# Prompt queries, scores and first search go half by half in the head, and three modulation blocks move there

## The chip, the cores and the metric

The kernel runs on one core of one Trainium2 chip. Its engines are TensorE (matmuls into PSUM), VectorE, ScalarE, GpSimd and SyncE (SP), each with its own stream of instructions; they meet at semaphores. Transfers from DRAM are issued by SP (weights) and by GpSimd (gathered rows) and share 16 DMA engines. The metric is the device time of one execution in microseconds; lower is better.

## The reference

Two trunk layers over a prompt (128 tokens) and a sample (256 tokens), width 1024, all in float32. Each layer first mixes tokens (four parallel mixers between one input and one output projection), then looks up experts. Scale, shift and gate of each half come from a modulation vector of six parts, made from a condition vector and `w_mod`.

```
def trunk_layer(x, mods, P, l, ctx):
    sh1, sc1, g1, sh2, sc2, g2 = mods
    h = rmsnorm(x, P['norm1'][l]) * (1 + sc1) + sh1
    mix, new = token_mix(h, P, l, ctx)          # conv | latent attention | retention | pooling
    x = x + g1 * mix
    h = rmsnorm(x, P['norm2'][l]) * (1 + sc2) + sh2
    x = x + g2 * peer(h, ...)
    return x, new

def peer(h, w_q, subkeys, u_tab, v_tab):         # 8 heads, 2 x 128 keys, 16 picks a head, 16384 experts
    q = (xt @ w_q).reshape(T, 8, 2, 64)
    s = einsum('thpd,hpnd->thpn', q, subkeys)
    s1, i1 = top_k(s[:, :, 0], 16); s2, i2 = top_k(s[:, :, 1], 16)
    cand = s1[..., :, None] + s2[..., None, :]   # 256 sums a head
    top_s, sel = top_k(cand, 16)
    eidx = ...                                   # i1 * 128 + i2 of the chosen ones
    gates = softmax(top_s)
    a = einsum('td,thkd->thk', x, u_tab[eidx])
    return einsum('thk,thkd->td', gates * gelu(a), v_tab[eidx])
```

Each token thus needs 128 rows of `u_tab` and 128 rows of `v_tab`, 4 KB each, gathered by number.

## The kernel before

**Tiles.** The tokens are cut in six tiles of 128, `t` = 0 to 5: tile 0 is the prompt and tiles 1, 2 the sample in layer 0; tile 3 is the prompt and 4, 5 the sample in layer 1 (`TILES`). A group `m` is the prompt or the sample of a layer: m = 0 is the prompt in layer 0, m = 1 the sample in layer 0.

**Rows.** Per tile GpSimd issues 128 gathers of U (`ubuf`, 8 slots) and 128 of V (`vbuf`, 7 slots), each 128 rows of 4 KB, one for each token (`fetch_u`, `fetch_v`, L2246). In its queue the first four U come alone, and from then on each U is followed by the V that is four picks behind. VectorE multiplies a U row with the normalised tokens held in two PSUM banks (`h2_bank`) and sums (L2189); ScalarE applies gelu to four sums, VectorE multiplies by the gates, and the V rows are added up on TensorE, through a diagonal matrix of coefficients (`diag`, `ysum`, L1276), or on VectorE (L2182). Four picks are a group: 32 groups a tile.

**The work beside the rows.** While a tile's rows run, the engines work on what the next tiles need: projection (`in`), mixers (`mla`, `ret`, `conv`, `pool`), output projection (`out`), second norm (`ln`, 2), query projection (`q`), scores (`score`) and search (`topk`). Each stage is cut in beats; `schedule()` writes one order of all beats that TensorE, ScalarE and VectorE each follow, every one with its own part of a beat. For the beats beside rows, `along(t, work)` deals them into the gaps between the 32 groups by the planner's costs (`loads`): it fills each gap up to a level and takes the lowest level at which all work fits ahead of the last two groups. The same costs decide how many rows of each group go to VectorE (`VECTOR_SHARE`).

**Head.** Ahead of the first gather lie the modulation blocks of layer 0, the prompt's projection and mixers, its output projection, norm, queries, scores and the first search. The search of tile 0 is in three parts: heads 0 and 1, heads 2 and 3, heads 4 to 7 (`SEARCHED`); a gather waits for the part that its pick belongs to (`picked_ready`). A part has 19 beats on VectorE: five that find the best 16 of each half (L2058 to L2066), one that makes the candidate sums, five that find the best 16 of these, then the softmax argument (L2094), which ScalarE exponentiates (L1645, beat 12 on ScalarE), and the lookups that end in the expert numbers `eidx` (L2122). VectorE's last beat waits for ScalarE's exponential.

**Prompt queries.** `w_q` has two column halves; half b holds heads 4b to 4b + 3. The order before is: half 0 (`qw` 0, L1217), half 1 (`qw` 1), each with a copy out of PSUM (L1606), then the turn of half 0 and of half 1 (`qt`, transposes L1227 and copies L1613), then all four score banks (L1257, copies L1635) and the search. Score banks 0 and 1 belong to heads 0 to 3.

**Modulation.** A block `(l, j)` is 512 of the 6144 columns of `w_mod[l]`, 4 transfers of 512 KB: `modrow` is the product (L915) with its copy to a row `mrow` (L1356), `modcol` turns the row into columns (L928, added to the bias in L1772). Blocks (0, 0) to (0, 9) are in the head; (0, 10) and (0, 11), the second gate, stand at the end of tile 0's work, and layer 1's twelve in tile 1's.

**Weights.** All weights come in blocks of 512 columns, four quarters each, in the order of use. SP issues a quarter as soon as its slot is free. In the head there are 20 slots: the ring of six and the not yet used row buffers. From the block after the head's last on there are the six of the ring. The first sample projection block and half of the second fill these six while the head still runs.

Of the kernel before, what the change touches and what calls it, by code (L numbers as in the profile page):

```python
# [52 lines left out]
IN_HEAD = 2  # L53
GATE_BEAT = 11
IN_FIRST = 1
IN_SECOND, IN_THIRD = 3, 6
# [18 lines left out]
SEARCHED = [[(0, 2), (2, 4), (4, 8)]] + [[(0, 4), (4, 8)]] * 5  # L75

# [27 lines left out]
def beats(stage):  # L104
# [19 lines left out]
    if kind == "score":  # L124
        return [(4, [("s", a[0], b) for b in range(4)])]
# [37 lines left out]
    if nt == 1:  # L163
        return [(5.2, [("qw", m, b)]) for b in range(2)] + [(1.7, [("qt", m, b)]) for b in range(2)]
# [191 lines left out]

def rows_of(m):

    return [(("ln", 2, t), 2) for t in TILES[m]]
# [14 lines left out]
def schedule():  # L374
# [66 lines left out]
    order += along(0, late + mixers(1) + queries(1) + search(1, 1, 1) + plain(mod_stages(0, range(10, 12)) + [("gatey", 0)]))  # L441
    order += along(1, plain([("finish", 0)] + choose(1)[2:] + choose(2) + mod_stages(1, range(12))
# [74 lines left out]
def hybrid_step(nc, a, c, outs):  # L517
# [20 lines left out]
    with ExitStack() as ctx:  # L538
# [346 lines left out]
        def _(pe):  # L885
# [319 lines left out]
            def query(m):  # L1205
# [3 lines left out]
                if len(TILES[m]) == 1:  # L1209
                    for b in range(2):  # L1210
                        key = ("qw", m, b)
                        n = block("peer_w_q", LAYER[m], key)
                        pe.wait_ge(bank_free[slot(*key)], use(*key))
                        for k in range(DC):
                            if k % 2 == 0:
                                pe.wait_ge(*landed(n, k))
                            mm = pe.matmul(psum[slot(*key)][:, 0:512], hT[:, k, span(TILES[m])], quarter(n, k, slice(0, 512)), start=(k == 0), stop=(k == DC - 1))  # L1217
                            if k in LAST_OF_QUARTER:
                                mm.then_inc(w_used, 1)
                        mm.then_inc(bank_filled[slot(*key)], 1)  # L1220
                        yield
                    for b in range(2):
                        key = ("qt", m, b)
                        pe.wait_ge(query_row_ready, nth("query_row", (m, b)))
                        pe.wait_ge(bank_free[slot(*key)], use(*key))
                        for i in range(4):
                            mm = pe.transpose(psum[slot(*key)][:, P * i:P * i + P], query_row[b][:, P * i:P * i + P], ident[:, :])  # L1227
# [18 lines left out]
            def score(t):  # L1246
# [3 lines left out]
                for b in range(4):  # L1250
                    pe.wait_ge(bank_free[slot("s", t, b)], use("s", t, b))
                    ps = psum[slot("s", t, b)]
                    for i in range(4):

                        h, g = 4 * (b // 2) + i, HD * (b % 2)
                        pe.wait_ge(qp_ready, nth("qp", (m, h)))
# [1094 lines left out]
```

## Time and profile before

| what | value |
|---|---|
| median of 3 runs (lowest, highest) | 2517.97 us (2517.7, 2520.21) |
| the profiled execution: its time, its span | 2520.76 us, 2519.0 us |
| busy share of the span: TensorE, VectorE, ScalarE, GpSimd | 75%, 67%, 22%, 61% |
| mean granted TensorE clock, as a share of full speed | 0.903 |
| moved | 939.90 MB, mean 373 GB/s |
| of it by GpSimd's queue (rows), by SP's queue (weights) | 809.28 MB, 127.39 MB |
| chain that ended last, by engine | VectorE 28%, DMA 27%, TensorE 19%, GpSimd 11% |

The shares are averages over stages with different limits. TensorE's busy time is modelled and is not a measure of its peak. The profile has one line for each kind of instruction with the line of the kernel (L2189) and the tiles it writes and reads (`ubuf<-ubuf,h_bank`); in the views by time, the first column is the start in microseconds from the span's start, the second the length, and the brackets hold the idle time of that engine ahead of it and what ended it.

### The profile page before, as it was taken

Reading aid. Unit: us, or ns where it says so; the run is one execution under the profiler, and the core shown is the slowest. Engines: PE = TensorE matmul, PEld = TensorE weight load, DVE = VectorE, ACT = ScalarE, POOL = GpSimd, SP = SyncE. Lnnn points to the kernel's source line nnn. Section 1 sums busy time; section 2 is a strip of 40 time slices with the busy share of each in tenths; the row PEclk is TensorE's granted clock in tenths of the full one; section 3 lists DMA queues with packets and bytes.
Section 4 is the critical chain, followed back from the end, with each engine's and each line's share of the span. In section 5 each row is a group of like instructions: output and inputs, shape, how many; then the busy total and the mean of one; then the engine's idle time right before and its main releaser. Section 6 shows DMA issues by size and latency. Waiting matters only on the chain.

```text
span 2519.0 us, 19520 instructions
## 1 busy us (share of the span) xinstructions
PE 1897.6 (75%) x5234; PEld 841.1 (33%) x5234; DVE 1690.5 (67%) x3772; ACT 558.3 (22%) x1378; POOL 1526.6 (61%) x1562
## 2 busy tenths in 40 slices
PE   7879888786777665696777778687677777777776
PEld 2434444442232222243332334345333223222222
DVE  0338786875999455567879667685978886554444
ACT  2422233221122002212322212422222111111111
POOL 2006565666777444666766755575677777677774
PEclk9879988898999767898888898898899999999999
DMA  9919988999999999999999999799999999999997
GB/s 339 364 45 389 404 333 291 358 382 405 409 409 409 399 373 362 360 378 406 373 406 406 379 395 407 274 368 342 374 409 409 409 409 409 396 410 409 409 410 303
DMA packets 299044, 939.90 MB, mean 373 GB/s; under 512 B 33765, under 2 KB 47433, under 8 KB 298937
## 3 DMA queue, kind: packets, MB, share of 16 engines
q0 software_dynamic: 222496, 809.28, 82.3%
q1 hardware_dynamic: 74376, 127.39, 13.8%
q10 hardware_dynamic: 2064, 2.00, 0.2%
q8 instruction: 44, 0.72, 0.1%
q14 instruction: 64, 0.52, 0.1%
HBM read 936.55 MB, written 2.00 MB: 373 GB/s over the span
## 4 chain that ended last, share of the span: by engine, by line
DVE 28%; DMA 27%; PE 19%; POOL 11%; issue 7%; ACT 4%; SPq 1%; DVEq 0%; ACTq 0%
DVE ubuf L2189 13%; DMA vbuf<-in_peer_v_dram,eidx 11%; PE ysum L1276 7%; DMA ubuf<-in_peer_u_dram,eidx 7%; POOL ubuf L2246 5%; POOL vbuf L2246 5%; DMA wring<-in_w_mod_dram 4%; DMA wring<-in_w_in_dram 3%; PE bank L976 3%; DVE acc L2182 3%; PE bank L1240 2%; PE bank L1199 1%; DVE scratch L2060 1%; ACT hT L1399 1%; DVE scratch L2062 1%
## 5 line engine op out<-in xcount | busy, mean ns | idle before, releaser
L1276 PE MATMUL ysum<-vbuf,diag 128*128 128x512 f32 x2364 | 1192.9, 642 | 336.8 <-DMA vbuf<-in_peer_v_dram,eidx 185.1
L2189 DVE CUSTOM_DVE_ANT_0 ubuf<-ubuf,h_bank 128x1024 f32<-128x1024 f32 x768 | 907.1, 1218 | 301.4 <-DMA ubuf<-in_peer_u_dram,eidx 285.1
L2246 POOL DMA_INDIRECT vbuf<-in_peer_v_dram,eidx x768 | 761.2, 991 | 513.1 <-PE ysum L1276 295.1
L2246 POOL DMA_INDIRECT ubuf<-in_peer_u_dram,eidx x768 | 752.1, 979 | 428.0 <-issue 197.6
L1276 PEld LDWEIGHTS ysum<-vbuf,diag 128*128 128x128 f32 x2364 | 445.4, 202 | 1037.6 <-issue 543.7
L1663 ACT ACTIVATE act_dot<-dot 128x4 f32<-128x4 f32 x192 | 39.4, 205 | 1160.3 <-DVE dot L2189 1158.2
L2182 DVE SCALAR_TENSOR_TENSOR acc<-vbuf,coef,acc 128x1024 f32<-128x1024 f32 x171 | 219.4, 1283 | 65.7 <-DMA vbuf<-in_peer_v_dram,eidx 54.9
L1674 ACT ACTIVATE diag<-ident,coef 128x128 f32<-128x128 f32 x591 | 201.6, 393 | 223.9 <-DVE coef L2194 169.0
L976 PE MATMUL bank<-wring,hT 128*128 128x512 f32 (+1 forms) x424 | 192.4, 605 | 31.1 <-DMA wring<-in_w_in_dram 21.6
L976 PEld LDWEIGHTS bank<-wring,hT 128*128 128x128 f32 x424 | 82.9, 199 | 135.0 <-issue 92.0
L915 PE MATMUL bank<-wring,cond 128*32 128x512 f32 x256 | 70.7, 788 | 43.0 <-DMA wring<-in_w_mod_dram 43.0
L2194 DVE TENSOR_TENSOR coef<-act_dot,gates 128x4 f32<-128x4 f32 x192 | 31.1, 162 | 100.0 <-ACT act_dot L1663 99.9
L1199 PE MATMUL bank<-wring,hT 128*128 128x512 f32 x184 | 81.6, 596 | 0.6 <-DMA wring<-in_w_out_dram 0.6
L1240 PE MATMUL bank<-hT,wring 128*128 128x256 f32 x256 | 63.1, 407 | 19.3 <-ACTq L1405 10.2
L2058 DVE MAX8 scratch<-scratch 128x8 f32<-128x128 f32 (+1 forms) x144 | 36.8, 323 | 44.9 <-ACTq L1638 44.2
L2189 DVE DVE_READ_ACCUMULATOR2_ANT dot<- 128x1 f32 x768 | 63.5, 83 | 0.0
L1772 DVE TENSOR_TENSOR modc<-bank,cols 128x8 f32<-128x8 f32 x21 | 3.5, 166 | 88.9 <-PE bank L928 88.9
L1240 PEld LDWEIGHTS bank<-hT,wring 128*128 128x128 f32 x256 | 52.1, 206 | 31.3 <-DMA wring<-in_peer_w_q_dram 10.7
L1663 ACT ACT_TABLE_LOAD x40 | 51.3, 1283 | 23.2 <-DVE dot L2189 17.7
L1199 PEld LDWEIGHTS bank<-wring,hT 128*128 128x128 f32 x184 | 35.3, 193 | 44.9 <-issue 43.4
L2060 DVE FIND_INDEX8 scratch<-scratch 128x8 uint32<-128x128 f32 (+1 forms) x144 | 44.6, 329 | 0.0
L2066 DVE FIND_INDEX8 scratch<-scratch 128x8 uint32<-128x128 f32 (+1 forms) x144 | 44.6, 329 | 0.0
(295 smaller groups left out, 1306.8 us busy)
## 6 DMA issues: line engine op xcount, KB each, us to landing
wring<-in_w_mod_dram SPq DMA_DIRECT2D x68, 512.0 KB, 15.4
wring<-in_w_in_dram SPq DMA_DIRECT2D x40, 512.0 KB, 12.5
wring<-in_w_out_dram SPq DMA_DIRECT2D x30, 512.0 KB, 11.6
ubuf<-in_peer_u_dram,eidx POOLq DMA_INDIRECT x768, 10.2
vbuf<-in_peer_v_dram,eidx POOLq DMA_INDIRECT x768, 10.2
wring<-in_peer_w_q_dram SPq DMA_DIRECT2D x24, 512.0 KB, 11.2
ubuf<-in_w_mod_dram SPq DMA_DIRECT2D x16, 512.0 KB, 11.6
wring<-in_w_in_dram SPq DMA_DIRECT2D x28, 256.0 KB, 12.4
```

What stands on the lines that cost most here:

```text
L915: mm = pe.matmul(ps[g:g + 32, :], cond[:, 2 * k:2 * k + 32], quarter(n, k, slice(0, 512)), start=(k < 4), stop=(k >= 4))
L976: mm = pe.matmul(ps[:, 0:width], hT[:, k, span([t])], quarter(n, k, slice(0, width)), start=(k == 0), stop=(k == DC - 1))
L1199: mm = pe.matmul(ps[:, :], yT[:, k, cc], quarter(n, k, slice(0, 512)), start=(k == 0), stop=(k == DC - 1))
L1240: mm = pe.matmul(ps[:, 0:T], quarter(n, k, slice(P * i, P * i + P)), hT[:, k, span(TILES[m])], start=(k == 0), stop=(k == DC - 1))
L1276: mm = pe.matmul(ysum[:, b, :], diag[:, (n - 1) % DIAGS, :], vbuf[:, pick % V_SLOTS, 512 * b:512 * b + 512], start=first and r == rows[0], ...
L1663: act.activation(act_dot[:, :], dot[:, :], ACT.Gelu_apprx_tanh).then_inc(gelu_done, 1)
L1674: act.activation(diag[:, (n - 1) % DIAGS, :], ident[:, :], ACT.Copy, scale=coef[:, i % 2, r:r + 1]).then_inc(diag_built, 1)
L2060: each(lambda k: dve.max_index(idx[k][:, 0:8], vals[k][:, 0:8], src[k]))
L2066: each(lambda k: dve.max_index(idx[k][:, 8:16], vals[k][:, 8:16], src[k]))
L2182: dve.scalar_tensor_tensor(out=acc[:, :], in0=vbuf[:, n % V_SLOTS, :], scalar=coef[:, i % 2, r:r + 1], in1=acc[:, :], op0=ALU.mult, op1=AL ...
L2189: dve.tensor_tensor_reduce(ubuf[:, n % U_SLOTS, :], ubuf[:, n % U_SLOTS, :], h2_bank[:, :, :].rearrange("p b n -> p (b n)"), 1.0, 0.0, ALU ...
L2246: pool.indirect_dma_start(buf[:, n % slots, :], None, rows, bass.IndirectOffsetOnAxis(eidx[:, t % 2, p:p + 1], 0))\
```

## The change

The head's end is written out beat by beat in a new function, `head_end`. The prompt's first query half is turned, and its two score banks made, ahead of the second query half; the search of heads 0 and 1 stands behind the first two score banks. Modulation blocks (0, 10), (0, 11) and (1, 0) are moved into the head: two rows beside the second norm, and the third between the two query halves. Their rows live in `vbuf`'s first slot (`mrow`), as those of the head before. The second norm's token copies and the sample's first norm come later on ScalarE. The first two beats of the sample projection, which stood ahead of the first rows, follow them; four beats of the second search part go ahead of the rows instead. GpSimd gets two waits: its first U gather for the last head block's product (the second query half), and its first V gather for the last modulation column.

```diff
-IN_HEAD = 2
-GATE_BEAT = 11
+SEARCH_AHEAD = 4
 IN_FIRST = 1
-IN_SECOND, IN_THIRD = 3, 6
+IN_SECOND, IN_THIRD = 5, 6
+HEAD_MODS = [(0, 10), (0, 11), (1, 0)]
...
+SCORED = [[(0, 1), (2, 3)]] + [[(0, 1, 2, 3)]] * 5
+QUERY_PARTS = {0: [("qw", 0), ("qt", 0), ("qw", 1), ("qt", 1)], 2: [("qw", 0), ("qw", 1), ("qt", 0), ("qt", 1)]}
...
+def head_end():
+
+    def one(kind, *a):
+        return [((kind, *a[:-1]), a[-1])]
+
+    picking = [(("topk", 0, 0), i) for i in range(len(beats(("topk", 0, 0))))]
+    got = one('out', 0, 0) + one('out', 0, 1) + one('out', 0, 2) + one('modrow', 0, 10, 0) + one('ln', 2, 0, 0) + one('modrow', 0, 11, 0)
+    got += one('ln', 2, 0, 1) + one('modcol', 0, 10, 0) + one('modcol', 0, 11, 0) + one('ln', 1, 2, 0) + one('q', 0, 0) + one('q', 0, 1)
+    got += one('score', 0, 0) + one('ln', 1, 2, 1) + one('modrow', 1, 0, 0) + one('q', 0, 2) + one('q', 0, 3) + picking[0:13] + one('score', 0, 1)
+    got += one('ln', 2, 0, 2) + one('ln', 1, 1, 0) + one('ln', 1, 1, 1) + picking[13:19] + one('modcol', 1, 0, 0)
+    return got
...
-    order += queries(0) + [(("score", 0), 0)] + rows_of(0)
+    order += head_end()
     project = [beat for _, beat in beats_of([("in", 1)])]
-    picking = plain([("topk", 0, 0)])
-    beside = [beat for _, beat in beats_of([("ln", 1, 1), ("ln", 1, 2)])]
-    beside += picking[:GATE_BEAT] + project[:IN_HEAD // 2] + picking[GATE_BEAT:] + project[IN_HEAD // 2:IN_HEAD]
-    late, rest = [], project[IN_HEAD:]
+    order += plain([("topk", 0, 1)])[:SEARCH_AHEAD]
+    late, rest = [], project
     for g, n in (1, IN_SECOND), (2, IN_THIRD):
         picking = plain([("topk", 0, g)])
+        if g == 1:
+            picking = picking[SEARCH_AHEAD:]
         for k in range(n):
             late += [rest.pop(0)] + picking[len(picking) * k // n:len(picking) * (k + 1) // n]
     late += rest
-    order += beside
-    order += along(0, late + mixers(1) + queries(1) + search(1, 1, 1) + plain(mod_stages(0, range(10, 12)) + [("gatey", 0)]))
-    order += along(1, plain([("finish", 0)] + choose(1)[2:] + choose(2) + mod_stages(1, range(12))
+    order += along(0, late + mixers(1) + queries(1) + search(1, 1, 1) + plain([("gatey", 0)]))
+    order += along(1, plain([("finish", 0)] + choose(1)[2:] + choose(2) + mod_stages(1, range(1, 12))
...
-            home = vbuf[:, 0, :] if l == 0 and j < 10 else hT[:, 0:4, :].rearrange("p f n -> p (f n)")
+            home = vbuf[:, 0, :] if l == 0 or (l, j) in HEAD_MODS else hT[:, 0:4, :].rearrange("p f n -> p (f n)")
...
             def fetch_v(n):
                 held = n - V_SLOTS
+                if n == 0:
+                    key = ("modcol", *HEAD_MODS[-1])
+                    pool.wait_ge(bank_filled[slot(*key)], use(*key))
...
             for n in range(total):
+                if n == 0:
+                    key = BLOCKS[head_blocks - 1][3]
+                    pool.wait_ge(bank_filled[slot(*key)], use(*key))
```

The query and score functions of TensorE and ScalarE run the same instructions as before, now in the order of `QUERY_PARTS` and `SCORED`.

## Rows read from the trace of the kernel before

**Rows 1.** The page, part 2: GB/s in 40 equal slices of the span.

```profile
GB/s 339 364 45 389 404 333 291 358 382 405 409 409 409 399 373 362 360 378 406 373 406 406 379 395 407 274 368 342 374 409 409 409 409 409 396 410 409 409 410 303
```

**Rows 2.** Stretches: length, busy of PE, PEld, DVE, ACT, POOL, clock, DMA share, GB/s.

```profile
186.90:300.00 113.10, 105.47 (x261) 47.36 (x260) 91.00 (x265) 30.17 (x63) 69.57 (x72) 0.99 1.01 389
300.00:560.00 260.00, 200.19 (x706) 115.62 (x704) 194.69 (x413) 74.44 (x172) 158.03 (x153) 0.88 0.91 343
560.00:615.00 55.00, 39.90 (x120) 16.63 (x120) 38.55 (x69) 9.76 (x24) 31.95 (x33) 0.88 1.03 405
615.00:800.00 185.00, 138.49 (x310) 53.93 (x311) 163.72 (x483) 35.24 (x100) 139.35 (x147) 0.95 1.03 409
800.00:1000.00 200.00, 128.93 (x409) 46.43 (x408) 111.05 (x194) 27.61 (x66) 90.60 (x93) 0.72 1.01 380
```

**Rows 3.** The chain that ended last, in the head: start us, us, what.

```profile
127.18 13.92 PE bank L1199 x32
...
149.60 9.65 PE h_bank L1217 x16
159.25 6.88 PE bank L1217 x16
...
195.06 10.57 DMA wring<-in_w_in_dram
```

**Rows 4.** Instructions in order of time, first search and first gathers.

```profile
170.37 0.87 DVE L2058 MAX8 scratch<-scratch 128x8 f32<-128x128 f32 x4 [25.18 <-ACTq L1638]
...
180.99 0.19 DVE L2094 TENSOR_TENSOR scratch<-scratch,stat 128x32 f32<-128x32 f32 x1
...
184.02 16.37 PE L976 MATMUL bank<-wring,hT 128*128 128x416 f32 x38 [2.43 <-ACTq L1405]
...
186.41 0.19 DVE L2122 TENSOR_TENSOR eidx<-scratch 128x32 uint32<-128x32 f32 x1
186.88 1.00 POOL L2246 DMA_INDIRECT ubuf<-in_peer_u_dram,eidx  x1 [144.27 <-DVE eidx L2122]
...
193.17 0.94 POOL L2246 DMA_INDIRECT vbuf<-in_peer_v_dram,eidx  x1 [0.31 <-issue]
...
199.88 1.22 DVE L2189 CUSTOM_DVE_ANT_0 ubuf<-ubuf,h_bank 128x1024 f32<-128x1024 f32 x1 [4.74 <-ACT h_bank L1683]
```

**Rows 5.** Instructions in order of time: modulation work, and SP's issues.

```profile
103.25 1.93 PE L915 MATMUL bank<-ubuf,cond 128*32 128x512 f32 x16
...
105.33 0.60 ACT L1356 ACTIVATE vbuf<-bank 128x512 f32<-128x512 f32 x1 [1.39 <-PE bank L915]
...
106.07 1.02 PE L928 MATMUL bank<-pair_sum,vbuf 128*128 128x2 f32 x8 [0.90 <-issue]
...
110.83 2.90 SPq L849 DMA_DIRECT2D vbuf<-in_peer_w_q_dram  x2
...
117.97 1.87 PE L928 MATMUL h_bank<-pair_sum,vbuf 128*128 128x2 f32 x8
...
135.97 4.39 SPq L849 DMA_DIRECT2D wring<-in_w_in_dram  x6
```

**Rows 6.** Stretches of two microseconds round TensorE's pauses, columns as in Rows 2.

```profile
112.00:114.00 2.00, 2.00 (x21) 0.86 (x20) 1.23 (x5) 0.75 (x1) 0.00 (x0) 0.94 1.06 406
142.00:144.00 2.00, 0.00 (x0) 0.00 (x0) 1.88 (x3) 0.00 (x0) 0.00 (x0) 1.00 1.03 371
144.00:146.00 2.00, 0.75 (x4) 0.75 (x5) 0.92 (x2) 0.20 (x1) 0.00 (x0) 0.62 0.86 331
154.00:156.00 2.00, 2.00 (x5) 0.91 (x4) 0.00 (x0) 0.00 (x0) 0.00 (x0) 0.82 0.00 0
```

**Rows 7.** The page, part 6: issues of the modulation weights.

```profile
wring<-in_w_mod_dram SPq DMA_DIRECT2D x68, 512.0 KB, 15.4
```

**Rows 8.** The chain that ended last, end of tile 0's rows.

```profile
569.58 11.26 DMA wring<-in_w_mod_dram
```

**Rows 9.** Instructions of ScalarE in order of time, tile 1's tokens placed.

```profile
619.21 1.10 ACT L1683 ACTIVATE h_bank<-h 128x512 f32<-128x512 f32 x2
```

More of the change, by code:

```diff
@@ L124, in beats @@
     if kind == "score":
-        return [(4, [("s", a[0], b) for b in range(4)])]
+        return [(4 / len(half), [("s", a[0], b) for b in half]) for half in SCORED[a[0]]]
     if kind == "topk":
@@ L163, in beats @@
     if nt == 1:
-        return [(5.2, [("qw", m, b)]) for b in range(2)] + [(1.7, [("qt", m, b)]) for b in range(2)]
+        return [(5.2 if kind == "qw" else 1.7, [(kind, m, b)]) for kind, b in QUERY_PARTS[m]]
     return [(1.7 * nt, [("qp", m, h)]) for h in range(PEER_H)]
@@ L1209, in query @@
                 if len(TILES[m]) == 1:
[L1210 to L1227, printed above, removed]
+                    for kind, b in QUERY_PARTS[m]:
+                        key = (kind, m, b)
+                        if kind == "qw":
+                            n = block("peer_w_q", LAYER[m], key)
+                            pe.wait_ge(bank_free[slot(*key)], use(*key))
+                            for k in range(DC):
+                                if k % 2 == 0:
+                                    pe.wait_ge(*landed(n, k))
+                                mm = pe.matmul(psum[slot(*key)][:, 0:512], hT[:, k, span(TILES[m])], quarter(n, k, slice(0, 512)), start=(k == 0), stop=(k == DC - 1))
+                                if k in LAST_OF_QUARTER:
+                                    mm.then_inc(w_used, 1)
+                        else:
+                            pe.wait_ge(query_row_ready, nth("query_row", (m, b)))
+                            pe.wait_ge(bank_free[slot(*key)], use(*key))
+                            for i in range(4):
+                                mm = pe.transpose(psum[slot(*key)][:, P * i:P * i + P], query_row[b][:, P * i:P * i + P], ident[:, :])
                         mm.then_inc(bank_filled[slot(*key)], 1)
@@ L1249, in score @@
                 pe.wait_ge(sk_ready, nth("sk", LAYER[m]))
[L1250 to L1256, printed above, removed]
-                        mm = pe.matmul(ps[:, P * i:P * i + P], qpT[g:g + HD, h, cc], skT[g:g + HD, h, :], start=True, stop=True)
-                    mm.then_inc(bank_filled[slot("s", t, b)], 1)
+                for half in SCORED[t]:
+                    for b in half:
+                        pe.wait_ge(bank_free[slot("s", t, b)], use("s", t, b))
+                        ps = psum[slot("s", t, b)]
+                        for i in range(4):
+                            h, g = 4 * (b // 2) + i, HD * (b % 2)
+                            pe.wait_ge(qp_ready, nth("qp", (m, h)))
+                            mm = pe.matmul(ps[:, P * i:P * i + P], qpT[g:g + HD, h, cc], skT[g:g + HD, h, :], start=True, stop=True)
+                        mm.then_inc(bank_filled[slot("s", t, b)], 1)
+                    yield
             def gatey(t):
@@ L1632, in score @@
                     act.wait_ge(cache_stored, 32 * (LAYER[M_OF[t]] + 1))
-                for b in range(4):
-                    act.wait_ge(bank_filled[slot("s", t, b)], use("s", t, b))
-                    act.activation(s_sb[:, 512 * b:512 * b + 512], psum[slot("s", t, b)][:, 0:512], ACT.Copy)\
-                       .then_inc(bank_free[slot("s", t, b)], 1)
-                    act.wait_ge(bank_free[slot("s", t, b)], use("s", t, b) + 1)
-                    act.sem_inc(scores_ready, 1)
+                for half in SCORED[t]:
+                    for b in half:
+                        act.wait_ge(bank_filled[slot("s", t, b)], use("s", t, b))
+                        act.activation(s_sb[:, 512 * b:512 * b + 512], psum[slot("s", t, b)][:, 0:512], ACT.Copy)\
+                           .then_inc(bank_free[slot("s", t, b)], 1)
+                        act.wait_ge(bank_free[slot("s", t, b)], use("s", t, b) + 1)
+                        act.sem_inc(scores_ready, 1)
+                    yield
             def topk(t, g):
```

24 lines of the change are left out of this document (11 added, 13 removed).

## The prediction

> **What bounds the kernel now.** I read the rate over the span first, then stretches of it, then the chain of waits and the instructions in order of time round the start of the gathers. The rate line [rows 1] is to be read for its holes: the plateau is 409 GB/s, and the one deep hole is the third slice (126 to 189 us), 45 GB/s: the head waits there for the first search. At the plateau a stretch costs its bytes and nothing else. The stretches [rows 2] say where that holds. From 186.9 to 300 the transfers are busy all the time (389 GB/s with the ramp in it). From 300 to 560, the sample mixers and queries beside tile 0's rows, the rate is 343: (409 - 343)/409 x 260 = 42 us of transfer time are lost there, so the chain of small work sets the pace. From 560 on it is 405, 409 and 380, with a DMA share of 1.01 or more: transfers again, up to tile 2.
>
> In the head the chain [rows 3] goes through the prompt's output projection (to 141.10), the first query half (149.60, 9.65 us) and the second (159.25, 6.88 us). The instructions in order [rows 4] then show the search starting at 170.37, the expert numbers at 186.41, the first gather at 186.88 with GpSimd having waited 144 us for them, the first V gather at 193.17 and the first row product at 199.88. So the path that opens the gathers is both query halves, both turns, all scores, and one search of two heads.
>
> **The change, part by part.**
>
> *Queries and scores by halves.* Heads 0 to 3 need only the first query half. Before, the search starts 170.37 - 166.13 = 4.24 us after the second half ends. In that time the first half's turn is already done; alone it must be waited for, one PSUM copy more, 0.60 us (the length of such a copy in [rows 5]). I call it 4.84. What the first half itself costs depends on the clock: 9.65 us as it ran, 6.88 if it runs like the second.
>
> *The clock.* TensorE stops at 141.10; the granted clock is still 1.00 at 142 to 144, 0.62 at 144 to 146, and back only in 154 to 156 (0.82) [rows 6]: the first query half ran mostly at 1.2 GHz. In the new order two modulation rows (1.93 us each [rows 5]) fill 141.10 to 144.96, the transposes follow at 145.25 as before, and two modulation columns (1.02 to 1.87 each [rows 5]) fill 147.2 to between 149.2 and 150.9; hT is ready at 149.6. Little is left of the two pauses; at the longer price the query half starts 1.3 us late. Against it: at 112 to 114, in a stretch of just such modulation work with pauses, the clock was on its way down (0.94) [rows 6]. I take 2.4 GHz, so 6.88, and keep 9.65 as the other end. The Trainium skill, "TensorE: Matmul & The Clock Gate", Part 1, says that the array's default is the throttled state and that activity releases it; the fall at 144 after TensorE stopped agrees. By that rule alone the idle-free order keeps the query half at 6.88; a sum without it would be 2.8 us worse.
>
> *First gather.* 149.60 + 6.88 + 4.84 = 161.3 for the search's start; its own steps to the first gather took 186.88 - 170.37 = 16.5 and are not interrupted on VectorE in the new order. That gives 177.8, against 186.88: **-9.0 us** (at 1.2 GHz 180.6, -6.3). The two modulation rows stand ahead of the transposes on TensorE: 3.86 us in a pause of 4.15, so nothing; at half speed they would end near 148.8, 3.6 us late.
>
> *The new waits of GpSimd.* Behind them stand all gathers, U and V, on one queue. The first U waits for the second query half: scores end near 160, then eight transposes (at most 2), a modulation row (1.93) and 9.65 at worst, 174, before 177.8. The first V waits for the last modulation column. ScalarE stands in the search's exponential until the argument is there, 10.6 us into the search (180.99 - 170.37), at 172; then come the exponential, four PSUM copies, one normalised tile, some 6 to 7 us, then TensorE's transposes and the column, 3 to 4: 181 to 183. The first V is due 193.17 - 186.88 = 6.3 us after the first U, at 184.1. Covered, by 1 to 3 us; if the cover goes, five U rows go out and the rest waits microsecond for microsecond. The Trainium skill, "SBUF — State Buffer", section "SBUF: two separate sides", warns that GpSimd's DMA issue is shut out while VectorE runs an operation in a two-port mode. That would hold the first gathers behind the four search steps that now follow. The trace disagrees for this mix: from 186.9 to 300 VectorE is busy 91.0 of 113.1 us and the rate stands [rows 2]; the sum has no term for it.
>
> *The weight queue.* The three blocks are 4 x 512 KB each [rows 7], 2.10 MB. SP's last head issue before is at 110.83, the next at 135.97 [rows 5], and the transfers lie idle from about 146 to 187. The blocks fall into this: the first two at 104 to 113 in the slots that the query blocks had, the query blocks behind them as out's weights are used, up to 141, landed by about 147 and needed at 149.6 (first half, asked first) and 163. The sample projection's first six quarters move from 135.97 to about 165 because they wait for the second query half's slots; they land by 175 and are used from 182. Cost: nothing. If a block did come late, its 5.1 us would be on the path.
>
> *What the later stages lose.* Blocks 10 and 11 of layer 0 stood at the end of tile 0, where the chain shows TensorE standing 11.26 us for one of them [rows 8] in a stretch at 405 GB/s. 4.19 MB at 409 GB/s are **-10.3 us** (bounds: 0, if the mixers now spread into those groups and the chain sets them too; -11.3, the wait seen). Block 0 of layer 1 goes from tile 1, at 409 up to 800 us: **-5.1 us** (0 to -5.5, at the 380 after 800).
>
> *Sample projection behind the first rows.* Two steps, 32 of the 38 matmuls that take 16.37 us from 184.02 [rows 4], 13.8 us. Now they start when the second sample tile's hT is ready, about 182, beside the first row products and not ahead of them: the same time as before. Rows of the first group then fill TensorE's wait of 10.57 us for projection weights [rows 3]. I take 0; bounds +13.8 (the steps hold the rows up) and -10.6 (the wait is wholly used). The planner's gaps of tile 0 gain two projection steps and lose two modulation rows and columns, near enough the same TensorE work, and four search steps of VectorE.
>
> **Sum.** -9.0 - 10.3 - 5.1 = -24.4 us. The profiled execution took 2520.76 (span 2519.0 and 1.8 round it): 2496.4. The median shown is 2517.97, 2.8 lower: **2493.6**.
>
> **The rivals.** (a) *Half of it*: the clock stays low (-6.3), and the end of tile 0 is set by the chain of work, so that the two blocks give nothing there; -6.3 - 5.1 = -11.4, 2506.6. For it: 42 us of lost transfers up to 560. Against: 405 GB/s in just the stretch that loses the blocks. (b) *More*: the rows use the projection's weight wait and VectorE's lead, some -8 on top, 2486. For it: VectorE is nearly full behind 199.88. Against: the transfers are too. (c) *The gathers don't open earlier than the last modulation column lets them*: a column at 190, 6 us after the first V is due, returns 6: 2500. The margin above speaks against it. (d) *Slower*: the projection is now on the row path. Its 13.8 us and the 10.6 of weights, asked for while rows already fill the transfers, come in tile 0, whose pace from 300 on is the chain's; the two blocks give nothing back. -9.0 - 5.1 + 24.4 = +10.3, 2528. It decides if the first row matmuls come more than 9 us later after the first gather than before, and tile 1's start (619.21 before [rows 9]) does not move forward. Against it: the stretch to 300 is bound by bytes, and these are the same. (e) *Nothing*: new vector shares and gaps in tile 0 return it all.
>
> **How the numbers follow.** The forecast 52%, with 2486 to 2502 as its own range; (a) 15%, (b) 9%, (c) 7%, (d) 12%, (e) 5%. About 5 us (0.2%) is what a measurement of this kernel can tell from no change. Faster: 52 + 15 + 9 + 7 = 83%; same 5%; slower 12%. The range holds the forecast, (a), (b) and (c) with some scatter: 2480 to 2512; (d), (e) and the far tails are left out.
>
> **What would show it.** First gather near 178 (181 at the lower clock); the granted clock 1.00 through the first query half; no wait of GpSimd at the first V gather; the rate at the plateau from 185 on; tile 1's h2 copies near 600, tile 2's another 5 us earlier in relation, and all after that shifted by 24 without change. A start of tile 1 later than 612 would make the middle term wrong; a first gather at 186 the first.

## The result, and the profile after

The changed kernel took 2507.88 us (median), the kernel before 2519.39 on the same chip: ratio 0.9951, 95% interval 0.9937 to 0.9964, so 12.3 us gained by that ratio. The forecast was 24.4, and 2507.88 us is above the 2493.6 named, though inside the range. The profiled execution took 2511.5 us, 3.6 over its median. Line numbers after are some 14 higher than before: the query product L1217 is now L1232, the row product L2189 is L2203, the gathers L2246 are L2260.

The head, instructions in order of time, after (answers to [rows 3, 4]):

```profile
148.10 8.83 PE L1232 MATMUL bank<-vbuf,hT 128*128 128x512 f32 x16 [1.13 <-ACTq L1419]
...
162.84 0.87 DVE L2072 MAX8 scratch<-scratch 128x8 f32<-128x128 f32 x4 [15.59 <-ACTq L1651]
...
173.47 0.19 DVE L2108 TENSOR_TENSOR scratch<-scratch,stat 128x32 f32<-128x32 f32 x1
...
179.95 1.00 POOL L2260 DMA_INDIRECT ubuf<-in_peer_u_dram,eidx  x1 [137.04 <-DVE eidx L2136]
...
185.65 13.66 PE L990 MATMUL bank<-wring,hT 128*128 128x416 f32 x32 [1.88 <-ACTq L1419]
186.26 0.94 POOL L2260 DMA_INDIRECT vbuf<-in_peer_v_dram,eidx  x1 [0.30 <-issue]
...
188.25 1.22 DVE L2203 CUSTOM_DVE_ANT_0 ubuf<-ubuf,h_bank 128x1024 f32<-128x1024 f32 x1
```

To be seen: the first gather comes 6.9 us earlier (186.88 before), the first V gather has no wait but its own issue (0.30), the first row product comes 11.6 us earlier (199.88 before), with the projection beside it. One execution stands on each side here. Over all profiles the first gather comes at 183.7 to 186.9 in the five kernels with the old head (before, e1, e6, e9, e10) and at 175.5 to 180.0 in the five whose head is the change's up to it (the change, e3, e5, e14, e15): 7.7 us earlier on average.

Stretches of two microseconds at the first query half, after (columns as in [rows 2]; answers to [rows 6]):

```profile
146.00:148.00 2.00, 0.98 (x9) 0.89 (x8) 0.33 (x2) 1.97 (x6) 0.00 (x0) 1.00 0.00 0
148.00:150.00 2.00, 1.90 (x4) 0.90 (x5) 0.00 (x0) 1.16 (x2) 0.00 (x0) 0.80 0.00 0
150.00:152.00 2.00, 2.00 (x3) 0.78 (x3) 0.00 (x0) 0.00 (x0) 0.00 (x0) 0.50 0.00 0
152.00:154.00 2.00, 2.00 (x5) 0.90 (x4) 0.00 (x0) 0.00 (x0) 0.00 (x0) 0.85 0.00 0
```

The granted clock fell to its lower level (0.50, 1.2 GHz) in the first query half, which took 8.83 us instead of 6.88.

Tile 0 in three stretches cut at the same events (first gather, the retention mixer's start, the scores of tile 1, tile 1's tokens placed), first before:

```profile
186.90:302.00 115.10, 107.47 (x266) 47.95 (x264) 91.00 (x265) 30.17 (x63) 71.26 (x73) 0.99 1.01 389
302.00:523.00 221.00, 170.56 (x610) 101.70 (x610) 161.40 (x292) 65.80 (x151) 129.34 (x123) 0.87 0.89 332
523.00:619.20 96.20, 70.78 (x220) 31.32 (x220) 73.54 (x193) 19.49 (x50) 62.23 (x64) 0.89 1.03 406
```

and after:

```profile
180.00:309.40 129.40, 114.17 (x281) 51.59 (x281) 102.00 (x277) 33.42 (x71) 78.78 (x81) 0.93 1.00 381
309.40:529.30 219.90, 169.62 (x606) 100.61 (x605) 152.70 (x280) 64.46 (x146) 128.54 (x123) 0.86 0.89 329
529.30:613.30 84.00, 61.15 (x172) 28.96 (x172) 73.12 (x191) 19.11 (x50) 52.90 (x55) 0.88 0.96 362
```

Read the last row of each, the tail behind the scores. Before, it runs at 406 GB/s with transfers always busy. After, its bytes are fewer (84.0 x 362 = 30.4 MB against 39.1; GpSimd has nine instructions fewer there, and the gate blocks are gone), and at 409 GB/s they would need 74.3 us; it takes 84.0. VectorE's work in it is no less (73.1 of 84.0). The first stretch holds more of VectorE than before (102.0 us against 91.0, 277 instructions against 265), and the mixers' stretch less (152.7 against 161.4, 280 against 292): one group of rows. So a group is done earlier, but the mixers' stretch does one fewer, and the tail still has as many as before.

Tile 1 starts at 613.28 (619.21 in [rows 9]): 5.9 us earlier where 19.3 were forecast. Tile 1 itself takes 399.1 us against 406.6, 7.5 less where 5.1 were forecast. The head gave 6.9 of 9.0. From tile 2's start (1012.36, before 1025.81) to the end the executions took 1499.1 and 1495.0 us; over all twenty profiles that remainder ranges from 1490.9 to 1500.4, for kernels of both kinds, and nothing is read from it here. So the loss lies inside tile 0, and on VectorE a wait stands out. VectorE's waits from 500 to 560, before:

```profile
DVE coef L2194 <- ACT act_dot L1663: 13.4, 4, 9.0
DVE scratch L2058 <- ACTq L1638: 3.4, 1, 3.4
```

and after:

```profile
DVE scratch L2072 <- ACTq L1651: 14.4, 1, 14.4
DVE coef L2208 <- ACT act_dot L1677: 13.0, 2, 8.5
```

The search's first step (L2058, now L2072) waits for tile 1's scores: 3.4 us before, 14.4 after.

### The profile page after: what moved, and what is told of

Same layout as the page of the kernel before. It is cut to its first block, busy times and chain, and to the rows that moved or that the text cites. A ratio compares the mean times of both kernels' runs of the same rounds, so it can differ in the third digit from the quotient of the medians.

```text
span 2509.7 us, 19519 instructions
## 1 busy us (share of the span) xinstructions
PE 1908.9 (76%) x5234; PEld 843.7 (34%) x5234; DVE 1689.6 (67%) x3772; ACT 559.7 (22%) x1378; POOL 1523.5 (61%) x1562
## 4 chain that ended last, share of the span: by engine, by line
DVE 28%; DMA 27%; PE 18%; POOL 11%; issue 8%; ACT 4%; SPq 0%; DVEq 0%; ACTq 0%; POOLq 0%
DVE ubuf L2203 13%; DMA vbuf<-in_peer_v_dram,eidx 12%; DMA ubuf<-in_peer_u_dram,eidx 7%; PE ysum L1290 6%; POOL ubuf L2260 6%; POOL vbuf L2260 5%; DMA wring<-in_w_mod_dram 4%; DMA wring<-in_w_in_dram 3%; PE bank L990 3%; DVE acc L2196 3%; PE bank L1252 2%; PE bank L1213 1%; PE bank L1232 1%; PE bank L929 1%; DVE scratch L2076 1%
## 5 line engine op out<-in xcount | busy, mean ns | idle before, releaser
L1290 PE MATMUL ysum<-vbuf,diag 128*128 128x512 f32 x2364 | 1206.5, 648 | 343.6 <-DMA vbuf<-in_peer_v_dram,eidx 200.4
L2203 DVE CUSTOM_DVE_ANT_0 ubuf<-ubuf,h_bank 128x1024 f32<-128x1024 f32 x768 | 906.8, 1218 | 287.9 <-DMA ubuf<-in_peer_u_dram,eidx 275.4
L2260 POOL DMA_INDIRECT vbuf<-in_peer_v_dram,eidx x768 | 764.3, 995 | 516.4 <-PE ysum L1290 303.4
L2260 POOL DMA_INDIRECT ubuf<-in_peer_u_dram,eidx x768 | 745.9, 971 | 418.2 <-issue 201.5
L929 PE MATMUL bank<-wring,cond 128*32 128x512 f32 x224 | 62.4, 792 | 43.9 <-DMA wring<-in_w_mod_dram 43.9
L2072 DVE MAX8 scratch<-scratch 128x8 f32<-128x128 f32 (+1 forms) x144 | 36.8, 323 | 53.7 <-ACTq L1651 53.0
L2203 DVE DVE_READ_ACCUMULATOR2_ANT dot<- 128x1 f32 x768 | 63.1, 82 | 0.0
L1252 PEld LDWEIGHTS bank<-hT,wring 128*128 128x128 f32 x256 | 51.9, 205 | 30.6 <-ACTq L1419 10.6
## 6 DMA issues: line engine op xcount, KB each, us to landing
wring<-in_peer_w_q_dram SPq DMA_DIRECT2D x26, 512.0 KB, 10.6
ubuf<-in_w_mod_dram SPq DMA_DIRECT2D x22, 512.0 KB, 11.6
```

The lines of the kernel that those rows point to most:

```text
L929: mm = pe.matmul(ps[g:g + 32, :], cond[:, 2 * k:2 * k + 32], quarter(n, k, slice(0, 512)), start=(k < 4), stop=(k >= 4))
L1252: mm = pe.matmul(ps[:, 0:T], quarter(n, k, slice(P * i, P * i + P)), hT[:, k, span(TILES[m])], start=(k == 0), stop=(k == DC - 1))
L1290: mm = pe.matmul(ysum[:, b, :], diag[:, (n - 1) % DIAGS, :], vbuf[:, pick % V_SLOTS, 512 * b:512 * b + 512], start=first and r == rows[0], ...
L2203: dve.tensor_tensor_reduce(ubuf[:, n % U_SLOTS, :], ubuf[:, n % U_SLOTS, :], h2_bank[:, :, :].rearrange("p b n -> p (b n)"), 1.0, 0.0, ALU ...
L2260: pool.indirect_dma_start(buf[:, n % slots, :], None, rows, bass.IndirectOffsetOnAxis(eidx[:, t % 2, p:p + 1], 0))\
```

## The experiments

Each gives its ratio to the kernel before, and in brackets the 95% interval; 0.001 is 2.5 us. A difference between two experiments is uncertain by some 5 us. "Tail" is the third stretch above, in one profiled execution each; single profiles of one stretch differ by some us.

**Bytes at the end of tile 0.** e1, on the kernel before:

```diff
+                        if what == "w_mod" and layer == 0 and c0 >= 512 * 10:
+                            w = 16
```

> The kernel before, with only 16 of the 512 columns of modulation blocks (0, 10) and (0, 11) transferred (the second gate is thus wrong; nothing else is left out): order, plan and every instruction stay. It prices the bytes alone at the end of tile 0. Theory 'bytes' (the prediction's): that stretch is bound by transfers, 4.06 MB less at 409 GB/s are -9.9 us: 2509. Theory 'search': the stretch holds VectorE's search for tile 1 beside the rows, and the blocks ride in what transfer time that leaves free: -1 to -4 us, 2515 to 2518.

0.9997 [0.9985, 1.0010]: nothing. Its tail:

```profile
524.20:617.90 93.70, 71.46 (x220) 34.21 (x220) 73.37 (x193) 19.46 (x51) 61.09 (x63) 0.85 1.00 380
```

The bytes went, the rate fell from 406 to 380, the stretch was 2.5 us shorter in this profile and the whole no faster: transfers at full rate were not the only thing that set this stretch. e10 cut blocks (1, 0) and (1, 1) of the kernel before to 16 columns in the same way (`layer == 1 and c0 < 512 * 2`):

> The kernel before with only 16 of 512 columns of blocks (1, 0) and (1, 1) transferred, in tile 1 (layer 1's first scale and shift are wrong; nothing else is left out): the same cut as for the gate blocks in tile 0, a tile later. Theory 'bytes hold in tile 1': -9.9, 2509 to 2511. Theory 'bytes never hold': 0 to -2, 2517 to 2519.

0.9988 [0.9973, 1.0002]; tile 1 took 406.2 us, as before (406.6). Bytes alone give next to nothing there either.

**Parts of the change.** e2 puts the gate blocks back, e4 moves three blocks of layer 1 instead of them, e12 adds a fourth block:

```diff
-HEAD_MODS = [(0, 10), (0, 11), (1, 0)]
+HEAD_MODS = [(1, 0)]                            # e2; gate blocks at tile 0's end again
+HEAD_MODS = [(1, 0), (1, 1), (1, 2)]            # e4; the same
+HEAD_MODS = [(0, 10), (0, 11), (1, 0), (1, 1)]  # e12; with e8's filler
```

> The changed kernel with blocks (0, 10) and (0, 11) put back at the end of tile 0's work (only (1, 0) moves). Theory 'bytes': the blocks did give their 10.3 us there, and something else (the projection beats behind the rows, 13.8 us) lost as much; putting them back costs +10: about 2518. Theory 'search': they gave nothing there, so putting them back costs 0 to +3: 2508 to 2511.

> The changed kernel with three blocks of layer 1, (1, 0), (1, 1) and (1, 2), in the head in place of (0, 10), (0, 11) and (1, 0); the two gate blocks are back at the end of tile 0. Theory 'bytes': the same bytes leave stretches bound by transfers: 0, about 2508. Theory 'search': tile 0 loses 0 to 3 us by the two blocks and tile 1, bound by transfers, gains 5.1 to 7.5 for each of two more: -7 to -15, 2493 to 2501.

> The changed kernel with block (1, 1) as a fourth in the head, behind (1, 0), and with the dense matmuls ahead of the first two columns that kept the clock at 1.00. Tile 1 is bound by transfers: -5.1 to -6.4; the second query half ends some 3 us later and the first V gather may wait 1 to 2: -4 to -6 against the changed kernel, 2501 to 2504. If the head has no room for it (first gather or first V gather 5 us later): 0.

e2 0.9973 [0.9961, 0.9986], e4 0.9943 [0.9924, 0.9962], e12 0.9940 [0.9923, 0.9957]. Against e2, the gate blocks' move is worth 5.5 us (tail 91.9, after 84.0). e2 and e4 (2.0 us under the change) came out between their two theories, e12 (2.8 under the change) below its 4 to 6. Tile 1 took 407.2 us on average in eight profiles with all twelve blocks in it, 397 to 400 with one moved, 396.7 and 397.9 with two (e12, e16), 386.2 and 392.7 with three (e4, e7).

e3 puts two projection beats ahead of the rows again; e7 does that in e4:

```diff
-    order += plain([("topk", 0, 1)])[:SEARCH_AHEAD]
-    late, rest = [], project
+    order += project[:1] + plain([("topk", 0, 1)])[:SEARCH_AHEAD] + project[1:2]
+    late, rest = [], project[2:]
```

> The changed kernel with the first two beats of the sample projection ahead of the first row group again, the rest as changed. Theory 'projection' (rival d's mechanism): the two beats on the row path cost 13.8 us, so this gives -10 to -14: 2494 to 2498. Theory 'search': the mixers come one row group earlier, but the tail is set by VectorE and takes the group back: 0 to -5, 2503 to 2508.

> The changed kernel with three blocks of layer 1 in the head in place of the two gate blocks and (1, 0), and with the first two projection beats ahead of the first rows. If tile 0 adds up from what single runs showed (projection beats -4 to -6, gate blocks +3 to +5 in tile 0, two more blocks out of tile 1 -6.4 each): 2507.9 - 5 + 4 - 13 = 2494 (2489 to 2499). If the prediction's prices held (projection beats -13.8 at most, bytes equal): 2494 to 2508 with tile 1 unchanged against the changed kernel's 399 us; the tile's own length tells the two apart (386 against 399).

e3 0.9948 [0.9930, 0.9967], the same as the change; e7 0.9932 [0.9912, 0.9952], at 2505.3 us well above its 2494. Where the projection stands is worth nothing that these runs can tell.

e11 leaves only the halves and the search ahead (`HEAD_MODS = []`, all three blocks back, projection beats as in e3):

> The changed kernel with all three modulation blocks back where they were before and the projection's first two beats ahead of the rows: only the query halves, the score halves and four search steps ahead of the rows are left of the change. Theory 'carried': the first gather comes 6 to 7 us earlier (181 at a falling clock) and all after it shifts: -6 to -8, 2511 to 2513. Theory 'absorbed': tile 0's length is set by the chain through the sample's norm, projection and mixers, which does not begin earlier, and by the level at which the planner fits it; tile 0 gets longer by what the gathers gain: 0 to -3, 2516 to 2519.

1.0025 [1.0010, 1.0040]: 6.3 us slower than before, though its first gather came at 178.8 and its scores 6.1 us earlier. Its tail took 103.7 us. Neither theory had a loss: the first term of the forecast, -9.0, had turned into one.

**VectorE in the tail.** e5 leaves out half of the best-16 search of tile 1's heads 0 to 3, e6 does it in the kernel before, e9 together with e1's cut of bytes:

```diff
+                if light is not None:
+                    for tile in light:
+                        dve.tensor_copy(tile[:, 0:len(src), 8:16], tile[:, 0:len(src), 0:8])...
```

> The changed kernel with half of the best-16 search left out for tile 1's heads 0 to 3, the search at the end of tile 0 (the second eight of each list are copies of the first eight, so tile 1's picks are wrong): some 10 us of VectorE less between the scores of tile 1 and tile 1's start, bytes and order the same. Theory 'search' (VectorE sets the end of tile 0, where 84.0 us at 362 GB/s lose 9.7 us of transfers): -7 to -10, 2498 to 2501. Theory 'elsewhere' (the rows' own chain or the order sets it): 0 to -2.

> The kernel before with the same half of tile 1's search left out. There the same stretch runs at 406 GB/s, and taking the two blocks' bytes away moved the time by -0.8 us only. Theory 'search': VectorE alone set it and the bytes filled its time: -7 to -10, 2509 to 2512. Theory 'both': transfers and VectorE are level there, so either alone gives little: 0 to -3, 2516 to 2519.

> The kernel before with both cuts of the earlier runs together: only 16 of 512 columns of blocks (0, 10) and (0, 11) transferred, and half of tile 1's first search left out (second gate and tile 1's picks wrong). Alone they gave -0.8 and +0.3 us. Theory 'level': transfers and VectorE bind the end of tile 0 equally, either one filling what the other leaves; together -6 to -10, 2510 to 2514. Theory 'third thing': neither binds, the in-order interplay of the rows' own steps does; together 0 to -3, 2517 to 2520.

e5 0.9931 [0.9911, 0.9951], about 5 us below the change, which is within the uncertainty, with a tail of 79.2 us; e6 1.0001 [0.9989, 1.0013]; e9 0.9983 [0.9972, 0.9995], 4.3 us, less than the 6 to 10 of its theory, where neither cut alone had given anything. This points to transfers and VectorE close together as bounds of the tail before, and to VectorE after the change; e15 below is the stronger evidence.

**The clock in the head.** e8, one 512-column matmul ahead of each of the first two modulation columns:

```diff
+                if (l, j) in HEAD_MODS[:2]:
+                    pe.matmul(ps[:, 0:512], ident[:, :], mrow(l, j), start=True, stop=True)
```

> The changed kernel with one 512-wide matmul more ahead of each of the two modulation columns beside the second norm (its result is overwritten at once), so that TensorE does not run tiny matmuls and pause there. Theory 'pause': the granted clock stays at 1.00 through the first query half, which then takes 6.9 us instead of 8.8, and the first gather comes near 178.5 although the columns end later. Theory 'no matter': the clock falls to 0.5 as before and the query half takes 8.8 to 9.7. In the whole time at most -1.5 us, less than the runs can tell.

0.9947 [0.9929, 0.9964]. Its stretches and its query half:

```profile
148.00:150.00 2.00, 2.00 (x12) 1.39 (x11) 0.17 (x1) 1.54 (x3) 0.00 (x0) 1.00 0.04 8
150.00:152.00 2.00, 2.00 (x6) 0.84 (x5) 0.00 (x0) 0.00 (x0) 0.00 (x0) 1.00 0.00 0
```

```profile
148.95 7.11 PE L1234 MATMUL bank<-vbuf,hT 128*128 128x512 f32 x16
```

The clock stayed at 1.00 and the first gather came at 178.1, 1.8 us earlier; the total did not follow. But the filler need not be the reason. e3 and e14 have no filler and the change's instructions up to there, and their query halves took 7.13 us at 1.00; in e4, e5, e7 and e15 they took 8.83, as in the change. e3, with its query half, and then e4:

```profile
148.00:150.00 2.00, 2.00 (x6) 0.87 (x5) 0.00 (x0) 0.61 (x1) 0.00 (x0) 1.00 0.00 0
147.39 7.13 PE L1232 MATMUL bank<-vbuf,hT 128*128 128x512 f32 x16 [1.12 <-ACTq L1419]
```

```profile
148.00:150.00 2.00, 2.00 (x4) 0.76 (x3) 0.00 (x0) 0.82 (x1) 0.00 (x0) 0.67 0.00 0
```

With filler the clock stayed in four kernels of four (e8, e12, e16, e18), without it in two of seven, one execution each: what the filler does is suggested and not shown.

**Where the lead goes.** The planner's deal of tile 0, that is, which beats it puts into which gap between the groups of rows, explains the wait of 14.4. Before, `along` put tile 1's last three query beats into gap 23 and the scores with the search's first beats into gap 24: a group of row products lay between. After, both are in gap 24. The level fell too, and the costliest gap with it, from 14.78 to 14.29 by the planner's costs, but that is not what put them together. A line of the change in `beats` is:

```diff
     if kind == "score":
-        return [(4, [("s", a[0], b) for b in range(4)])]
+        return [(4 / len(half), [("s", a[0], b) for b in half]) for half in SCORED[a[0]]]
```

Tile 0's two score beats, of two banks each, cost 2 and 2. Every other tile has one beat of all four banks, and its cost became 1 where it had been 4, for the same work. Worked out with the planner's code: with 4 put back, the changed kernel's level is the same and the scores go to gap 25, behind the queries' 24; with 1, the kernel before has queries and scores together in gap 24. No run changed this cost alone. VectorE follows the written order: it comes to the search while TensorE still multiplies queries, and stands there with a group of row products behind it. Its instructions in order of time, after:

```profile
517.43 0.16 DVE L2208 TENSOR_TENSOR coef<-act_dot,gates 128x4 f32<-128x4 f32 x1 [8.49 <-ACT act_dot L1677]
532.03 1.65 DVE L2072 MAX8 scratch<-scratch 128x8 f32<-128x128 f32 x8 [14.44 <-ACTq L1651]
533.71 1.22 DVE L2203 CUSTOM_DVE_ANT_0 ubuf<-ubuf,h_bank 128x1024 f32<-128x1024 f32 x1
```

Four kernels hold the scores and the search one gap later, so that a group of rows lies ahead of them again, in this way (24 in e13 and e14, where the first rows' gaps are as before, 25 in e15):

```diff
                     p, v = left[0][0]
+                    if left[0][1] == (("score", 1), 0) and i < 25:
+                        break
```

e13 is e11 with it, e14 is e3, e15 the change itself, e16 the four blocks of e12 in e14:

> The version of e11 (halves and search ahead, no block moved, projection beats ahead of the rows), with tile 1's scores and best-16 kept one gap later in the order of tile 0's rows, gap 24 as in the kernel before instead of 23. Theory 'displaced group': e11 lost the gather's lead because its mixers' stretch held one group of rows fewer (15 of 16), and that group, about 10 us, ran in the tail. Given back, the tail is again some 94 to 96 us as before and the lead is kept: 8 to 12 us below e11, that is 2 to 6 us below the kernel before (2513 to 2517 us). Rival 'absorbed elsewhere': the mixers' stretch grows by what the group needs, or tile 1's start is held by its blocks; unchanged, 2525 to 2528.

> The version of e3 (the change with the projection beats ahead of the rows), with the scores kept at gap 24 instead of 23. Displaced group: 5 to 10 us below e3, 2496 to 2501 us, about what was forecast for the change. Rival: as e3, 2506.

> The changed kernel as it is, with the scores held one gap later (25 instead of 24; 9 groups ahead of the mixers, 16 in their stretch, 7 behind). Displaced group: 5 to 10 us below the changed kernel, 2498 to 2503. Rival: tile 1's search on VectorE, 73 us of the 84 us tail, sets the end by now; 0 to 3 us below, 2505 to 2508.

> Four blocks in the head ((0,10), (0,11), (1,0), (1,1)), a 512-column matmul ahead of each of the first two modulation columns as in e8, projection beats ahead of the rows, scores kept at gap 24. If the parts add: e14's time less 1 for the clock and 1 to 4 for the fourth block, 2488 to 2497. If the tail is set by VectorE's search, no better than e14 or e4, 2499 to 2503.

e13 1.0004 [0.9991, 1.0016], e14 0.9906 [0.9889, 0.9923], e15 0.9904 [0.9889, 0.9920], e16 0.9932 [0.9917, 0.9947]. The hold alone is worth 5.3 us (e11 to e13, where 8 to 12 were expected), 10.6 (e3 to e14) and 11.8 (the change to e15); e15 ran in 2495.4 us. Its instructions at the same place, with the row products ahead of the search:

```profile
515.50 0.16 DVE L2210 TENSOR_TENSOR coef<-act_dot,gates 128x4 f32<-128x4 f32 x1 [9.21 <-ACT act_dot L1679]
515.70 1.22 DVE L2205 CUSTOM_DVE_ANT_0 ubuf<-ubuf,h_bank 128x1024 f32<-128x1024 f32 x1
...
529.58 0.16 DVE L2210 TENSOR_TENSOR coef<-act_dot,gates 128x4 f32<-128x4 f32 x1 [5.25 <-ACT act_dot L1679]
533.16 1.65 DVE L2074 MAX8 scratch<-scratch 128x8 f32<-128x128 f32 x8 [3.42 <-ACTq L1653]
```

and its stretches of tile 0:

```profile
179.90:306.70 126.80, 114.62 (x279) 51.68 (x277) 102.17 (x277) 31.79 (x69) 78.90 (x81) 0.92 1.00 389
306.70:530.50 223.80, 172.83 (x611) 102.16 (x610) 161.28 (x292) 65.73 (x151) 129.33 (x123) 0.86 0.87 326
530.50:605.30 74.80, 60.28 (x172) 27.50 (x172) 63.64 (x178) 18.13 (x47) 54.69 (x56) 0.93 1.03 408
```

VectorE's 161.3 us are back in the mixers' stretch, its work in the tail is 9.5 us less, and the tail runs at 408 GB/s again, 9.2 us shorter with the same bytes (30.5 MB). The wait tells all kernels apart: 3.4 us in each of those before or with the hold (e1, e6, e9, e10, e13 to e18), 13.8 to 15.5 in each of the others. In e11 and e13 the tails are

```profile
516.90:620.60 103.70, 76.07 (x224) 35.68 (x224) 82.02 (x205) 20.86 (x53) 62.36 (x63) 0.84 0.98 376
```

```profile
518.80:616.10 97.30, 71.92 (x224) 30.78 (x224) 72.36 (x192) 19.69 (x51) 62.50 (x63) 0.91 1.02 399
```

e16 missed its sum by some 12 us. Its first gather came at 182.7 and its first row product at 206.4, 12 us after e14's. The fourth block isn't shown to be the cause of the late gather: 6.7 of its 7.2 us stood already at the second norm's transposes (149.16 against 142.43), and in e12, with the same four blocks, the gather came at 178.4.

The hold mends one place only. The score beat's cost of 1 acts in layer 1 too: beside tile 2's rows the changed planner has tile 3's scores in gap 19 with the last queries (gap 20 before). VectorE's wait for them, before and after:

```profile
1296.61 1.64 DVE L2058 MAX8 scratch<-scratch 128x8 f32<-128x128 f32 x8 [2.65 <-ACTq L1638]
```

```profile
1275.40 1.64 DVE L2072 MAX8 scratch<-scratch 128x8 f32<-128x128 f32 x8 [10.87 <-ACTq L1651]
```

It is 2.65 in the five kernels with the old planner (before, e1, e6, e9, e10) and 9.3 to 10.9 in the other fifteen, with the hold or without. Tile 2 takes 398.7 us on average in the five and 401.2 in the fifteen. No run mends this wait, so its price is not known.

Two last runs: e17 is the change with the hold and no block moved (`HEAD_MODS = []`), e18 is e15 with e8's filler.

> The changed kernel with no block moved (gate blocks back at the end of tile 0, layer 1's first block back in tile 1), projection beats behind the first rows as in the change, scores held at gap 25 as in e15: the forecast's first two terms alone, with the deal of rows given back. In e13 the gather came 8.5 us earlier and the first row product only 3.2, as it waited 14.4 us for the tile's tokens behind the projection; behind the rows that wait is gone. Theory 'the lead is a term of its own once the deal is mended': tile 1 starts 6 to 10 us before 619, total 2510 to 2515 us. Rival 'the lead is worth nothing without the blocks moved' (the gate blocks' beats set the end of tile 0 anyway, as in e13): 2518 to 2522.

> e15 (the changed kernel with the scores held at gap 25) with a 512-column matmul ahead of each of the first two modulation columns as in e8, so that the first query half runs at full clock. If the 1 to 2 us that e8 gained in the head carry on: 2493 to 2494.5; else as e15, 2495.4.

e17 1.0001 [0.9991, 1.0012]; e18 0.9922 [0.9908, 0.9936]. The filler gives nothing in e18 either, although its first gather came at 176.9. e17 says that the lead without the blocks gives nothing in the median even with the deal mended. Its profile shows tile 1's start at 612.1, 7.1 us earlier; but that execution was the lowest of eleven (2510.86, 7.4 below the median), so where the others lose those 7 us was not seen.

## Why the prediction was wrong

**The step that failed** is the sentence on the planner, "The planner's gaps of tile 0 gain two projection steps and lose two modulation rows and columns, near enough the same TensorE work". The deal was put at nothing because the work was near enough the same; the deal goes by the planner's costs, and the change had made the score beat's cost 1 instead of 4. So the scores and the search came into the gap of the query beats, VectorE stood 14.4 us instead of 3.4, and a group of row products stayed in the tail, where VectorE then was the bound. The runs show the price of that place: 11.8 us (the change to e15), against a shortfall of 12.1. That the cost put it there is worked out from the code. Rival (e) named "new vector shares and gaps", but as a thing that returns everything, and unworked.

**First gather, -9.0:** found 6.9, and 7.7 on average over ten profiles. The clock was the weak point named: TensorE went through transposes and 128x2 columns with pauses until 148, and the query half took 8.83 us. The 6.88 taken in the forecast was nearly met in e3 and e14 (7.13 us at 1.00) and missed in the other five kernels without filler, with the same order of work, so which of the two came was luck. The Trainium skill, "TensorE: Matmul & The Clock Gate", Part 1, says that the array's default is the throttled state and that activity releases it; e8, with two wide matmuls more (7.11 us at 1.00), agrees, but e3 held the clock without them. The lead itself was mis-sized in the total: with the deal mended and no block moved it is worth +1.0 us (e13) and +0.3 (e17), each interval within 4 us, and not -9. In e13 part of it goes at once:

```profile
DVE ubuf L2213 <- ACT h_bank L1707: 14.4, 1, 14.4
```

VectorE waits there for the tile's tokens, copied late on ScalarE (4.74 us in [rows 4]), and the first row product is only 3.2 us earlier. In e17 that wait is gone and the rest stays open, as said.

**Blocks, -10.3 and -5.1:** together 24.7 us (e13 to e14) and 24.4 (e17 to e15) where the deal is mended, 15.4 forecast. In the stages: the tail 12.9 and 10.5 us shorter, tile 1 8.0 and 8.7; some 4 to 5 us aren't in either. These sums count the lead first. No run moved the blocks without the lead, so part of the blocks' 24 us may be a lead that pays only when the blocks are out of the way. The size of the gate blocks' term was about right and its reason, bytes at 409 GB/s, only half of it: e1 took the bytes away for nothing. It seems that a block is worth its time where its beats on TensorE, ScalarE and VectorE go with it and VectorE has room; these beats were not taken away by themselves. The term of tile 1 was mis-sized (bound -5.5), and bytes aren't its reason: e10 took those of two blocks away and tile 1 stayed. Nor are there fewer waits for blocks in tile 1's chain: five of 9 to 23 us before, in e10 and after alike. What the moved block saves there stays open. The first two of the five, after:

```profile
828.49 22.51 DMA wring<-in_w_mod_dram
...
860.71 17.93 DMA wring<-in_w_mod_dram
```

**Projection behind the rows, 0:** right within the runs' uncertainty: +0.8 us (e3 to the change), -0.5 (e14 to e15). **GpSimd's waits, 0:** right; the first V had no wait in the change. The cover is thin: in e5, with the same head, that V stood 0.8 us for the last modulation column. **The weight queue, 0:** no run speaks against it for three blocks. The Trainium skill's rule in "SBUF — State Buffer", section "SBUF: two separate sides", that VectorE can shut GpSimd's DMA issue out while it runs an operation in a two-port mode, shows no more here than before: in e15's tail VectorE is busy 63.6 of 74.8 us at 408 GB/s.

**The rivals.** (a), 2506.6, has the number, but not by its reasons alone: the clock did fall, and the gate blocks did give 5.5 us. (b), 2486, was reached by no run. (c) and (d) fell: no wait at the first V, and tile 1 started earlier. (e) had the place, and it returned 11.8 us, not all. That e15, at 2495.4, comes near the forecast's 2493.6 is luck as far as its terms go: counted as above, the blocks gave 9 us more than their terms and the lead 9 less.

**The test that spoke.** "A start of tile 1 later than 612 would make the middle term wrong": it came at 613.28, and the rate in the tail was 362, where the plateau had been forecast. It showed the place, the end of tile 0, but not the term: with the deal mended, e15 has tile 1's start at 605.25 and 408 GB/s in the tail.

## What to carry to other kernels

Where a planner deals small work between rows, a change of one beat's cost can change which instruction an in-order engine meets first, here by the line that splits the score beat; print the costs and the deal of both versions beside each other before pricing anything downstream of them, and look for a wait whose length has jumped, in every tile. A stretch whose transfers run at full rate can have a second bound just under the first, as the tail had here; removing bytes then pays only down to that one, so work out what the next engine needs there. And when a forecast's sum is met, test its terms alone, and in both orders where they may depend on each other: here two were off by 9 us in opposite directions in the one order that was run.

## What the runs showed of the hardware

In the change TensorE was busy 0.98 of 2 us from 146 to 148, with 128x2 columns and a pause, and the granted clock was 1.00 there; the query half, wide matmuls, began at 148.10, and the clock went to 0.80 and 0.50 under it (1.2 GHz) and back to 1.00 by 154 to 156. The same instructions kept 1.00 in e3 and e14, and e3's busy time from 146 to 148 was 0.88 of 2 us. So one execution's clock in so short a stretch does not tell what another will be granted. At 1.00 the query half took 7.11 to 7.13 us and at the falling clock 8.83. Neither e8 nor e18, where the clock stayed up, ran measurably faster for it.
